# Routing of a mixture-of-experts layer: output projection by column half, choice from raw logits, gather by a stationary one-hot

**Profiler page.** How to read it: one execution, slowest core, us unless ns; L and a number is a source line. 1 busy time by engine, 2 the same in 40 slices (tenths; PEclk the granted TensorE clock), 3 DMA queues, 4 the chain that set the end, 5 groups by cost and what they waited for, 6 DMA issues and landing times.

```text
span 1388.6 us, 19242 instructions
## 1 busy us (share of the span) xinstructions
PE 1341.9 (97%) x7166; PEld 1174.6 (85%) x7166; DVE 1043.4 (75%) x957; ACT 889.5 (64%) x932; POOL 82.9 (6%) x67
## 2 busy tenths in 40 slices
PE   6999989999989999889999999999999999999996
PEld 6889978888978899777888888988888889889885
DVE  5786566544457775767889898898898898988984
ACT  6575535443446755546777687777776877877773
POOL 0220000000003200000000000000000010000000
PEclk9999999999999999989999999999999999999999
DMA  7633345665546434498999999999999999999991
GB/s 252 221 92 122 122 152 189 207 189 166 176 154 209 128 92 134 157 390 290 317 379 380 375 391 380 370 373 389 373 382 376 376 381 381 373 389 372 381 354 48
DMA packets 180525, 381.29 MB, mean 275 GB/s; under 512 B 8650, under 2 KB 63476, under 8 KB 180468
## 3 DMA queue, kind: packets, MB, share of 16 engines
q1 hardware_dynamic: 175248, 369.12, 74.6%
q0 software_dynamic: 2304, 8.39, 2.3%
q10 hardware_dynamic: 2916, 3.01, 0.7%
HBM read 374.20 MB, written 6.29 MB: 274 GB/s over the span
## 4 chain that ended last, share of the span: by engine, by line
PE 89%; DVE 4%; ACT 4%; issue 2%; DMA 1%; ACTq 0%; SPq 0%; POOLq 0%; DVEq 0%
PE ps L1017 17%; PE ps L1019 17%; PE ps L1018 17%; PE ps L628 8%; PE ps L630 7%; PE ps L629 7%; PE ps L635 2%; PE ps L636 2%; PE ps L637 2%; ACT w_hi L1172 2%; PE ps L1070 1%; DVE w_lo L1510 1%; PE ps L744 1%; PE ps L751 1%; DVE mix L1688 1%
## 5 line engine op out<-in xcount | busy, mean ns | idle before, releaser
L1748 DVE TENSOR_TENSOR w_lo<-mix,w_hi 128x2048 fp32r<-128x2048 f32 (+2 forms) x192 | 394.7, 2068 | 81.4 <-ACT w_hi L1379 80.3
L1379 ACT CAST w_hi<-mix 128x2048 fp32r<-128x2048 f32 (+2 forms) x190 | 329.3, 1737 | 129.5 <-PE ps L1019 129.5
L1017 PE MATMUL ps<-w_hi,eT_hi 128*128 128x512 f32 (+1 forms) x768 | 289.8, 377 | 1.1 <-DVE eT_lo L1895 1.1
L1018 PE MATMUL ps<-w_lo,eT_hi 128*128 128x512 f32 (+1 forms) x768 | 285.7, 372 | 0.0
L1019 PE MATMUL ps<-w_hi,eT_lo 128*128 128x512 f32 (+1 forms) x768 | 285.7, 372 | 0.0
L1510 DVE TENSOR_TENSOR w_lo<-raw,w_hi 128x2048 fp32r<-128x2048 f32 (+4 forms) x94 | 198.7, 2119 | 114.3 <-ACT w_hi L1172 113.4
L1172 ACT CAST w_hi<-raw 128x2048 fp32r<-128x2048 f32 (+4 forms) x94 | 166.6, 1777 | 123.2 <-PE ps L630 106.5
L1748 DVE TENSOR_TENSOR w_lo<-raw,w_hi 128x2048 fp32r<-128x2048 f32 (+1 forms) x96 | 209.7, 2201 | 17.5 <-ACT w_hi L1379 16.9
L1379 ACT CAST w_hi<-raw 128x2048 fp32r<-128x2048 f32 (+1 forms) x96 | 175.3, 1842 | 40.6 <-PE ps L1019 37.7
L1017 PEld LDWEIGHTS ps<-w_hi,eT_hi 128*128 128x128 f32 x768 | 144.7, 188 | 20.3 <-DVE eT_lo L1895 1.1
L1019 PEld LDWEIGHTS ps<-w_hi,eT_lo 128*128 128x128 f32 x768 | 144.5, 188 | 20.4
(11 more groups left out here) (194 smaller groups left out, 1948.5 us busy)
## 6 DMA issues: line engine op xcount, KB each, us to landing
mix<-in_expert_w_gate_up_dram SPq DMA_DIRECT2D x79, 1024.0 KB, 7.9
raw<-in_expert_w_gate_up_dram SPq DMA_DIRECT2D x49, 1024.0 KB, 7.8
mix<-in_expert_w_down_dram SPq DMA_DIRECT2D x49, 1024.0 KB, 8.9
mix<-in_expert_w_gate_up_dram SPq DMA_DIRECT2D x48, 768.0 KB, 9.0
raw<-in_expert_w_down_dram SPq DMA_DIRECT2D x31, 1024.0 KB, 8.8
raw<-in_w_in_dram SPq DMA_DIRECT2D x28, 1024.0 KB, 5.4
raw<-in_dense_w_gate_up_dram SPq DMA_DIRECT2D x16, 1024.0 KB, 5.2
raw<-in_expert_w_gate_up_dram SPq DMA_DIRECT2D x16, 768.0 KB, 8.1
```

What stands on the lines that cost most here:

```text
L1017: pe.matmul(out_, l_hi, w_hi[q][:, cols], start=first, stop=False, skip_group_check=True)
L1018: pe.matmul(out_, l_hi, w_lo[q][:, cols], start=False, stop=False, skip_group_check=True)
L1379: act.copy(w_hi[q][:, 0:m], e_raw[raw_of(p, first)][:, 0:m]).then_inc(e_hi_ready, 1)
L1748: dve.tensor_tensor(w_lo[q][:, 0:m], e_raw[raw_][:, 0:m], w_hi[q][:, 0:m].bitcast(F32), ALU.subtract).then_inc(e_split, 1)
```

**Starting point.**

| what | before |
|---|---|
| median of three runs | 1391.2 us |
| the profiled execution's own time | 1390.43 us |
| its span | 1388.6 us |
| TensorE matmul busy | 1341.9 us (97%) |
| VectorE busy | 1043.4 us (75%) |
| ScalarE busy | 889.5 us (64%) |
| chain that ended last | TensorE 89%, VectorE 4%, ScalarE 4%, issue 2% |
| last expert stage, mean DMA rate by slices | about 370 to 390 GB/s |

**Computes.**

```python
x = x + token_mixer(x, ...)            # ends in merged @ w_out
h = rms_norm(x, ffn_norm)              # x * rsqrt(mean(x * x) + eps) * gain
logits = h @ router_w                  # 256 x 8
top_v, top_i = top_k(logits, 2)
probs = softmax(top_v)
for e in range(8):                     # gate is 0 where e was not chosen
    y = y + gate[:, e] * ((silu(h @ w_g[e]) * (h @ w_u[e])) @ w_down[e])
x = x + y
```

**Change tried.** The last output projection's second tile is finished one column half after the other, and each half is added to x and turned as soon as it is there; logits are formed by half. The choice of experts compares raw logits, without the factor 1/rms of the token, which is one positive number per row. The one-hot of item 0 carries that factor as its value; it is the stationary operand of four matmuls that gather rows of x (not of h), 512 columns at a time, into two banks; VectorE multiplies them by the gain row, and eight transposes give the layout that the experts want. The softmax, the number of items, the columns for the later items, the one-hot that later serves the gate column, the gain of tile 1, and the two writes to HBM (rows of h of tile 1, and x) come after the gather. VectorE's splits of weight units 2 and 3 of the first item are behind the gather as well, with the softmax between them. Unit 0 of the first gate block waits for the first half of the gathered columns alone, unit 1 for the second.

```diff
@@ -384,6 +384,8 @@
         r128 = [mix[:, o + 128 * j:o + 128 * j + 128].rearrange("p (t e j) -> p t e j", t=NT, e=NEXP) for j in range(2)]
+        first_hot = mix[:, o:o + NT * CAP].rearrange("p (t c) -> p t c", t=NT)
+        first_h = mix[:, 0:D]
         o = part(16)
@@ -869,34 +873,42 @@
-                for t in range(NT):
-                    for w in range(4):
-                        u = U["wo", l, w]
+                def project_out(t, w, halves):
+                    u = U["wo", l, w]
+                    if t == 0:
+                        ready(u)
+                    for kk in range(2):
+                        kt = 2 * w + kk
                         if t == 0:
-                            ready(u)
-                        for kk in range(2):
-                            kt = 2 * w + kk
-                            if t == 0:
-                                pe.wait_ge(merged_ready, DT * l + kt + 1)
-                            for half in range(2):
-                                t_ = tile["wo", l, t, half]
-                                if kt == 0:
-                                    start(t_)
-                                at = kk * D + half * 512
-                                last = three(ps[t_.bank][:, :], own(merged, kt, t), u, slice(at, at + 512), kt == 0, kt == DT - 1)
-                                if kt == DT - 1:
-                                    last.then_inc(filled[t_.bank], 1)
-                        if t == 1 and w < 3:
-                            done_with(last, u)
-                        if t == 1 and w == 1:
-                            if l == 0:
-                                turn_normed(1, 0)
-                            else:
-                                turn_x(0)
-
-            def turn_x(t):
-
-                for half in range(2):
+                            pe.wait_ge(merged_ready, DT * l + kt + 1)
+                        for half in halves:
+                            t_ = tile["wo", l, t, half]
+                            if kt == 0:
+                                start(t_)
+                            at = kk * D + half * 512
+                            last = three(ps[t_.bank][:, :], own(merged, kt, t), u, slice(at, at + 512), kt == 0, kt == DT - 1)
+                            if kt == DT - 1:
+                                last.then_inc(filled[t_.bank], 1)
+                    if t == 1 and w < 3 and 1 in halves:
+                        done_with(last, u)
+
+                for w in range(4):
+                    project_out(0, w, range(2))
+                for w in range(2):
+                    project_out(1, w, range(2))
+                if l == 0:
+                    turn_normed(1, 0)
+                    for w in range(2, 4):
+                        project_out(1, w, range(2))
+                else:
+                    turn_x(0, range(2))
+                    for half in range(2):
+                        for w in range(2, 4):
+                            project_out(1, w, (half,))
+
+            def turn_x(t, halves):
+
+                for half in halves:
                     evacuated(tile["wo", DEPTH - 1, t, half])
@@ -979,18 +991,21 @@
                 r_ = tile["route"]
-                for t in range(NT):
-                    if t:
-                        turn_x(t)
-                    for half in range(2):
-                        evacuated(tile["xT", t, half])
-                    if t == 0:
-                        start(r_)
-                        pe.wait_ge(router_set, 1)
-                    for kt in range(DT):
+                def logits(t, half):
+                    evacuated(tile["xT", t, half])
+                    for kt in range(4 * half, 4 * half + 4):
                         last = pe.matmul(ps[r_.bank][:, t * NEXP:(t + 1) * NEXP], xT[:, kt, t * P:(t + 1) * P],
                                          router[:, kt, :], start=kt == 0, stop=kt == DT - 1)
-                last.then_inc(filled[r_.bank], 1)
+                    return last
+
+                pe.wait_ge(router_set, 1)
+                start(r_)
+                turn_x(1, (0,))
+                logits(0, 0)
+                turn_x(1, (1,))
+                logits(0, 1)
+                logits(1, 0)
+                logits(1, 1).then_inc(filled[r_.bank], 1)
@@ -1025,6 +1040,8 @@
                     p = up_at(j) + piece
+                    if first and j == 0 and piece < 2:
+                        pe.wait_ge(gath_lo, piece + 1)
                     pe.wait_ge(e_split, unit_no(i, p) + 1)
@@ -1089,19 +1106,25 @@
                 pe.wait_ge(first_sel, 1)
-                pe.wait_ge(h_gained, NT)
+                for half in range(2):
+                    for t in range(NT):
+                        last = pe.matmul(ps[4 + half][:, :], first_hot[:, t, :], x[:, t, half * 512:(half + 1) * 512], start=t == 0,
+                                         stop=t == NT - 1)
+                    last.then_inc(first_rows, 1)
                 for g in range(2):
+                    pe.wait_ge(first_staged, g + 1)
                     for m in range(4):
-                        cols = slice((4 * g + m) * P, (4 * g + m + 1) * P)
-                        for t in range(NT):
-                            last = pe.matmul(ps[6 + g][:, m * CAP:(m + 1) * CAP], h[:, t, cols], sel[:, t, :], start=t == 0,
-                                             stop=t == NT - 1)
+                        last = pe.transpose(ps[6 + g][:, m * CAP:(m + 1) * CAP], first_h[:, (4 * g + m) * P:(4 * g + m + 1) * P],
+                                            ident)
                     last.then_inc(gath_done, 1)
             def item(i, first=False):
-                pe.wait_ge(gath_lo, i * 2 + 2)
+                if not first:
+                    pe.wait_ge(gath_lo, i * 2 + 2)
                 gate_up_e(i, 0, first)
-                if not first:
+                if first:
+                    places(1)
+                else:
                     down_last(i)
@@ -1137,7 +1160,6 @@
             gather_first()
-            places(1)
             item(0, True)
@@ -1409,20 +1431,21 @@
             mixer(1)
+            def keep_rows(t):
+                act.wait_ge(h_gained, t + 1)
+                act.dma_start(h_rows[t * P:(t + 1) * P, :], h[:, t, :]).then_inc(h_out, 16)
+
             square(3, 0)
             copy_high_e(0, 0, True)
+            turned_x(0)
             copy_high_e(0, 1, True)
-            turned_x(0)
+            keep_rows(0)
             copy_high_e(0, 2, True)
             turned_x(1)
             square(3, 1)
-            for t in range(NT):
-                act.wait_ge(h_gained, t + 1)
-                act.dma_start(h_rows[t * P:(t + 1) * P, :], h[:, t, :]).then_inc(h_out, 16)
-            act.dma_start(out[0].rearrange("(t p) c -> p t c", p=P), x[:, :, :]).then_inc(x_out, 16)
             act.wait_ge(route_ready, 1)
             act.activation(r16[4], r16[1], ACT.Exp).then_inc(route_exp, 1)
-            act.activation(e_act[:, 0:16], r16[1].rearrange("p t e -> p (t e)"), ACT.Silu)
+            act.activation(ss_h[:, 0, :], r16[1].rearrange("p t e -> p (t e)"), ACT.Silu)
             copy_high_e(0, 3, True)
@@ -1463,6 +1486,9 @@
                         turned_high_e(i * FF, BLOCKS[-1])
+                    if p == 8 and first:
+                        keep_rows(1)
+                        act.dma_start(out[0].rearrange("(t p) c -> p t c", p=P), x[:, :, :]).then_inc(x_out, 16)
                     if p == 9 and not first:
@@ -1696,8 +1722,8 @@
-            def add_to_x(t, *key):
-                for half in range(2):
+            def add_to_x(t, *key, halves=range(2)):
+                for half in halves:
                     t_ = tile[(*key, t, half)]
@@ -1790,14 +1816,14 @@
             add_to_x(0, "wo", 1)
-            split_low_e(0, 0, True)
-            split_low_e(0, 1, True)
-            turned_x(0)
             dve.wait_ge(g_row_in, 16)
             gained(0)
-            add_to_x(1, "wo", 1)
+            split_low_e(0, 0, True)
+            turned_x(0)
+            add_to_x(1, "wo", 1, halves=(0,))
+            split_low_e(0, 1, True)
+            add_to_x(1, "wo", 1, halves=(1,))
             turned_x(1)
-            gained(1)
@@ -1806,30 +1832,27 @@
             lg, less, tmp16, chosen, ex = r16[0], r16[1], r16[2], r16[3], r16[4]
-            dve.tensor_tensor(lg, view(t_.bank, NT, NEXP), rs_x.unsqueeze(2).broadcast_to([P, NT, NEXP]),
-                              ALU.mult).then_inc(drained[t_.bank], 1)
-            dve.wait_ge(drained[t_.bank], t_.done)
+            raw_lg = view(t_.bank, NT, NEXP)
+            lower = con("lower8").rearrange("p (e j) -> p e j", e=NEXP).unsqueeze(1).broadcast_to([P, NT, NEXP, NEXP])
+            step(dve.tensor_copy(lg, raw_lg))
             other = lg.unsqueeze(2).broadcast_to([P, NT, NEXP, NEXP])
             own = lg.unsqueeze(3).broadcast_to([P, NT, NEXP, NEXP])
```

(63 more changed lines are left out.)

**Estimate beforehand.** Only an earlier start of the TensorE-bound expert stream counts: the gather's last subtraction at 615.8 plus VectorE's 15.4 us gives 631.2, so TensorE resumes 1.9 us earlier. Forecast 1389.2 us, range 1386.3 to 1391.9.

**Effect.** The edit hardly moved the run time (+0.18%).

| | before | after |
|---|---|---|
| median | 1390.8 us (14 runs) | 1392.7 us (14 runs) |
| ratio of after to before | | 1.0018, 95% interval 1.0010 to 1.0026 |
| profiled execution, own time | 1390.43 us | 1391.98 us |
| its span | 1388.6 us | 1390.1 us |

The account below looks back on a forecast made before the run.

Parts of the forecast that it names:

- the last subtraction: End of the work behind item 0's gather on VectorE: forecast near 615.8 us against 619.6 before, 3.8 us earlier.
- VectorE's row: VectorE's work from the gather to the first hidden product: 15.4 us, ending at 631.2 and setting when TensorE resumes.
- the size of the gather: Gather of item 0 on TensorE: 2048 columns where 4096 took 5.33 us, so about 2.7 to 3.4 us.
- the front: Stretch from the last output projection through logits and choice to the one-hot: one-hot ends near 609.0 instead of 612.7.
- What the new form of the gather adds: Behind the gather's matmuls: a multiply, eight transposes, a cast and a subtraction, the last ending near 615.8 us.
- the end of the logits: Logit matmuls on TensorE: half need only the first tile, so they end about 2.9 us earlier, near 605.0.
- TensorE would begin its first block earlier: First expert block on TensorE: begins four us earlier, then waits some five us for VectorE.
- the strongest way to slower: Gather no earlier than before: VectorE's row from 619.6 ends at 635.0, time 1393 us; slower overall had chance 0.05.
- The low clock after the wait: TensorE's clock behind its wait for VectorE, granted 0.82 from 630 to 635 us before: counted equal in both kernels.

**Why the prediction was wrong.**

The prediction said 1389.2 us, some 2 us faster; the change is slower by 0.18% (0.10 to 0.26%), 1392.7 us.

**The main cause.** VectorE got more work between the gather and the first hidden product (two weight splits, the softmax and the columns of the later items, the gain of tile 1), and the gather ended no earlier to make room for it. In the profile, the last subtraction of the gather ends at 619.60 us after and at 619.62 us before; the work from there to the hidden product took 15.16 us without a pause, against 13.44 us before, in which VectorE still idled 5.8 us. Call this work VectorE's row: its end releases TensorE. So TensorE resumed at 634.81 instead of 633.12 us, and that 1.7 us stays to the end: the last expert matmul starts 1.7 us later. Where one of the splits was put into the 3.94 us in which VectorE waits for the gather, the row fell to 12.95 us, TensorE's wait from 4.65 to 2.44 us, and the time from 1.0018 to 0.9989 of the kernel before.

**The step that failed: the size of the gather.** The prediction took the old gather for 32 matmuls of 128 columns, 4096 in all, and the new one for 2048, and so cut 5.33 us to between 2.7 and 3.4 us. But the x32 in the trace counts instructions: the source has 16 matmuls there (8 column groups, 2 tiles), so one float32 matmul is two of them. The four matmuls of 512 columns are shown as eight instructions (the eight float32 transposes behind them as eight). Both gathers stream 2048 columns, and the new one took 5.47 us. The last subtraction was to end at 615.8 us and ended 3.8 us later: the gather itself was 2.1 to 2.8 us longer than forecast, the one-hot ended 2.2 us later than forecast (611.20 instead of 609.0, of which some 1.3 us were lost to a low clock in the projection of that profile), and what follows the gather was 0.6 to 1.3 us shorter than the sum had left for it. With half the gather left out, which is 1024 columns, the time fell from 1.0018 to 1.0003 of the kernel before. That is no gain over the kernel before, so the front, below, was sized too high as well.

**The price of a float32 column.** In the run whose gather was put back to its old form the 2048 columns took 6.67 us, nearly all at a granted clock of 0.50 (0.55 in the mean), while 512 columns of a float32r matmul at that clock take 0.43 us (the steps of the slowed projection in the changed kernel): 6.67 / (4 x 0.43) = 3.9 times as long per column. The Trainium skill's page "FP8 and Floating Point Precision", section "TensorE Precision Notes", states that true FP32 makes four passes through the array; the 3.9 agrees.

**What the new form of the gather adds.** The multiplication by the gain row and the transposes stand behind the last product: from the gather's end to the last subtraction's end 2.79 us, against 1.35 us before and 1.35 us with the old form put back. These 1.44 us take back most of what the choice from raw logits and the later softmax gave (the one-hot started 1.6 us earlier in the profile); that the two cancel to within 0.02 us at the last subtraction is chance. The prediction had these steps in its sum, so this term was not the one that failed.

**The front, sized too high.** The one-hot was to end 3.7 us earlier. From the projection's last unit to the one-hot's start it took 25.41 us before, and 22.8 to 23.3 us in the four variants of the changed kernel whose projection kept the full clock: 2.1 to 2.7 us. In the profile of the changed kernel 1.27 us of that were lost to a lower clock in the projection. The term that was too large is the end of the logits, put 2.9 us earlier; it came 0.95 us earlier in the profile (606.96 instead of 607.91 us) and 1.5 to 2.0 us in those four, counted from the projection's last unit. The prediction took the 16 instructions at 605.09 us for the logits of both tiles, of which half could go ahead. They are the second tile's eight matmuls, two instructions each; the first tile's 16 had run at 601.44 us, ahead of the last turn of x. The change put 24 instructions (2.74 us) behind that turn, where 16 (2.82 us) had stood, so it moved part of the first tile's logits back instead of forward. How much of the shortfall is due to this, no run shows. Undoing the column halves alone left the time at 1.0021, so they are not what made it slower, and in the profiles they are worth about 0.25 us.

**What was right.** That VectorE's row would set when TensorE resumes (15.4 us were predicted, 15.16 measured), that TensorE would begin its first block earlier (1.0 us, where four were forecast) and then wait some five us (4.65), and the strongest way to slower: a gather that ends no earlier, a hidden product near 635.0 us (634.76) and a time of 1393 us (1392.7). With the gather taken for half as long, slower was given a chance of 0.05. The low clock after the wait was rightly set as equal: with 19 spare matmuls in the wait, the stretch from the resumption to the second hidden product took 13.09 us; it took 15.01 us in the changed kernel and 14.69 us before, so of the difference at most some 0.3 us belongs to the clock.

**What stays open.** From the projection's last unit to TensorE's resumption it took 46.32 us before and 47.97 us with the spare matmuls in TensorE's wait, a kernel whose work is the changed one's up to there, with the same full clock in the projection; these 1.65 us and the 0.3 us of the clock behind make 2.0 of the measured 2.5 us (interval 1.4 to 3.6). With one split moved into VectorE's wait for the gather (0.9989 of the kernel before), with the gain of tile 1 ahead of the choice (0.9996) and with the spare matmuls (0.9995) the times fell by 1 to 2 us more than the stages did; the intervals, 1.4 to 1.8 us to either side, do not say whether that is more than scatter.

**What to carry to other kernels.**

Before the count in a line of a trace is turned into columns or operations, set it against the loops of the source: a float32 matmul stood as two instructions here, and two terms of the forecast, the gather's length and the logits' end, rested on taking that count for matmuls. When work is moved off one path, add it up on the engine that receives it and look for that engine's idle time: the split that cost 2.2 us behind the gather cost nothing in the gap during it. An earlier start of a stage is worth nothing where its consumer is released by another engine; TensorE began the first expert block 1.0 us earlier and resumed behind it 1.7 us later.

**What the runs showed of the hardware.**

The same stall of 2.13 to 2.14 us ahead of the projection's last unit was followed by a lower clock in three of eight profiles and by the full clock in five, with the same instructions; where it fell, some 1.3 us were lost on the spot (4.33 to 4.36 us instead of some 3.06 up to the second addition to x). The gather's duration moved with it: 5.46 to 5.49 us where the projection had been slowed, 6.21 to 6.67 us for the same columns behind the changed front where it had not. The granted clock over the gather was 0.66 to 0.67 in the first and 0.55 to 0.59 in the second; it began at 0.50 in all of them, and it was back at 1.00 from 615.0 us in the changed kernel, 3.7 us after the gather's start, and only for the last 1.2 us or less in those with the long gather. In the kernel before it was 0.70, and the gather took 5.33 us. A single profile's difference of a microsecond in such a stretch is therefore no evidence, unless the clock of the windows is equal.
